# Where the seven-product feed-forwards begin: sums of x kept in PSUM, other orders on VectorE, ScalarE and GpSimd

### What is the reference?

```python
def rms_norm(x, g):
    y = xf * lax.rsqrt(jnp.mean(xf * xf, axis=-1, keepdims=True) + RMS_EPS)
    return y * g
def swiglu(x, w_gate, w_up, w_down):
    return (jax.nn.silu(x @ w_gate) * (x @ w_up)) @ w_down
x = x + 0.5 * swiglu(rms_norm(x, g), w_gate, w_up, w_down)    # FFN_DIM = 2816
```

### What was edited?

- The sums T1 to T4 are made in the four banks of `psb` (`t_bank(k)`), one after another, in the order T3, T1, T2, T4: ScalarE writes g x there, VectorE subtracts in place, ScalarE and VectorE take high and low part from there. The copies in SBUF go, and with them the waits of unit 2's first copies. The first down step waits for T4's last low instead.
- In feed-forwards 1 to 3 the scaled up tile and the product stay in the `psa` bank; TensorE's next use of that bank waits for the low (`bank_left`). In feed-forward 0 they stay in `ut`.
- VectorE does each low right behind its own sums; ScalarE scales T1 behind the second half's hidden tile; GpSimd splits pieces 0 and 1 of unit 1 before it subtracts for T1.
- In feed-forward 0 the bias table is one matmul and one copy, done behind the first gate/up step; the norm's second sum comes at (0, 1) and no longer at (1, 0); the last two normalisation lows come before the first reciprocal.

```diff
-BIAS_GROUPS = 4
+BIAS_GROUPS = 1
...
+    def bank_left(i, off, h):
+        n = 2 * off + h + 1
+        return [(gate_out, GP * i + n), (act_split, GU * i + n)] if i else [(up_out, GP * i + n)]
...
-            bank_free = [(up_out, GP * i + 2 * off + h - 1)]
+            bank_free = bank_left(i, off - 1, h)
...
-            if i == 0 and (off, h, k) in ((0, 1, 3), (1, 0, 1)):
-                pe_norm_sum(pe, N_FFN[i], 1 - h)
+            if i == 0 and (off, h, k) in ((0, 1, 3), (0, 1, 7)):
+                pe_norm_sum(pe, N_FFN[i], k // 4)
...
+            if (cc, q) == (0, 0):
+                pe.wait_ge(t_low, t_made(i, 4, KT - 1))
...
+    def act_x12(act, i):
+        act.wait_ge(x_upd, OUT_BASE[f"ffn{i}"])
+        act.wait_ge(n_std, 2 * (SUM_OF[N_FFN[i]] + 1))
+        for k in range(KT):
+            nc.scalar.activation(t_bank(k), x[:, 1, k, :], ACT.Copy, scale=gain_of(i, k)).then_inc(t_gain, 1)
+    def act_t1(act, i):
+        for k in range(KT):
+            act.wait_ge(t_diff, KT * i + k + 1)
+            act.wait_ge(t_low, t_made(i, 3, k))
+            nc.scalar.activation(t_bank(k), t1_sum[:, k, :], ACT.Copy, scale=gain_of(i, k)).then_inc(t_gain, 1)
+            nc.scalar.activation(t1_hi[:, k, :], t1_sum[:, k, :], ACT.Copy, scale=gain_of(i, k)).then_inc(t_hid, 1)
...
-        act_sums(act, i, 1)
+        act_x12(act, i)
         act_gate_up(act, i, 0, 0)
         act_sums(act, i, 3)
         act_gate_up(act, i, 0, 1)
+        act_t1(act, i)
...
+        for j in range(1 if i == 3 else 0, 2):
+            split_lo(pool, u0 + 1, j)
         pool.wait_ge(n_lo, 16 * (N_FFN[i] + 1))
...
         for k in range(KT):
             nc.gpsimd.tensor_tensor(t1_sum[:, k, :], x[:, 1, k, :], x[:, 0, k, :], ALU.subtract).then_inc(t_diff, 1)
-        for j in range(1 if i == 3 else 0, 3):
-            split_lo(pool, u0 + 1, j)
+        split_lo(pool, u0 + 1, 2)
...
+            nc.vector.scalar_tensor_tensor(out=t_bank(k), in0=x[:, 0 if t == 4 else 1, KT + k, :], scalar=gain_of(i, KT + k),
+                                           in1=t_bank(k), op0=ALU.mult, op1=ALU.subtract).then_inc(t_sum, 1)
```

More of the change, by code:

```diff
@@ L563, in t_made @@
     def t_made(i, t, k):
-        return 4 * KT * i + KT * (1, 3, 2, 4).index(t) + k + 1
+        return 4 * KT * i + KT * (3, 1, 2, 4).index(t) + k + 1
     def t_summed(i, t, k):
@@ L594, in steps_behind, with t_bank @@
         return range(first, first + STEPS[v][n])
+    def t_bank(k):
+        return psb[:, k, 0:HT]
     def bank_of(i, m, v):
@@ L632, in pe_product @@
         if earlier < 0:
-            pe.wait_ge(up_out, GP * (i + 1) - (1 if earlier < -2 else 0))
+            for s, n in bank_left(i, PLAIN - 1, (earlier + 4) // 2)[:1 if earlier % 2 == 0 and i else 2]:
+                pe.wait_ge(s, n)
         else:
@@ L695, in act_gate_up @@
         act.wait_ge(prod_done, n)
-        nc.scalar.activation(act_hi[:, off % 4, half(h)], ut[:, h, :], ACT.Copy).then_inc(act_hid, 1)
+        nc.scalar.activation(act_hi[:, off % 4, half(h)], up_of(i, h), ACT.Copy).then_inc(act_hid, 1)
     def act_item(act, i, v, item):
@@ L909, in dve_product @@
         dve.wait_ge(silu_done, n + 1)
-        nc.vector.tensor_tensor(ut[:, h, :], gt[:, h, :], ut[:, h, :], ALU.mult).then_inc(prod_done, 1)
-        dve_low(dve, i, off, h)
+        nc.vector.tensor_tensor(up_of(i, h), up_of(i, h), gt[:, h, :], ALU.mult).then_inc(prod_done, 1)
+        dve.wait_ge(act_hid, GU * i + 2 * off + h + 1)
+        nc.vector.tensor_tensor(act_lo[:, off % 4, half(h)], up_of(i, h),
+                                act_hi[:, off % 4, half(h)].bitcast(F32), ALU.subtract).then_inc(act_split, 1)
     def dve_sum(dve, i, t):
         for k in range(KT):
[L916 to L920, removed]
-            else:
-                dve.wait_ge(t_gain, 2 * KT * i + (KT if t == 2 else 0) + k + 1)
-            nc.vector.scalar_tensor_tensor(out=to, in0=first, scalar=gain_of(i, KT + k), in1=second, op0=ALU.mult,
-                                           op1=ALU.subtract).then_inc(t_sum, 1)
+            if t == 3:
+                dve.wait_ge(t_gain, 2 * KT * i + k + 1)
+            else:
+                dve.wait_ge(t_low, t_made(i, t // 2, k))
+            nc.vector.scalar_tensor_tensor(out=t_bank(k), in0=x[:, 0 if t == 4 else 1, KT + k, :], scalar=gain_of(i, KT + k),
+                                           in1=t_bank(k), op0=ALU.mult, op1=ALU.subtract).then_inc(t_sum, 1)
     def dve_sum_low(dve, i, t):
@@ L931, in dve_sum_low @@
                 dve.wait_ge(t_gain, 2 * KT * i + KT + k + 1)
[L932 to L939, removed]
+            lo, hi = {1: (t1_lo[:, k, :], t1_hi[:, k, :]), 2: (t2_lo[:, k, :], t2_hi[:, k, :]),
+                      3: (t3_lo[:, k, :], t3_hi[:, k, :]), 4: (sp_lo[:, k, half(1)], sp_hi[:, k, half(1)])}[t]
+            nc.vector.tensor_tensor(lo, t_bank(k), hi.bitcast(F32), ALU.subtract).then_inc(t_low, 1)
     def dve_u2(dve, i, v):
@@ L2275, in pe_bias @@
             n = RELS // BIAS_GROUPS
-            nc.tensor.matmul(psb[0:NH, q, 0:n], spare[0:BUCKETS, BIAS_COL:L_ROW.start], spare[0:BUCKETS, L_ROW.start + q * n:L_ROW.start + (q + 1) * n],
+            nc.tensor.matmul(psb[0:NH, 3, 0:n], spare[0:BUCKETS, BIAS_COL:L_ROW.start], spare[0:BUCKETS, L_ROW.start + q * n:L_ROW.start + (q + 1) * n],
                              start=True, stop=True).then_inc(out_mm, 1)
```

71 lines of the change are left out of this document (25 added, 46 removed).

### What does the profiler show before the change?

One profiled execution on the slowest core, in us unless ns is written; L12 is line 12 of the kernel. 1 busy time (PEld: TensorE's weight loads), 2 busy tenths in 40 slices (PEclk: granted clock), 3 DMA queues, 4 the chain that ended last, 5 costly groups with the idle time before them and its releaser, 6 DMA issues.

```text
span 2438.8 us, 42113 instructions
## 1 busy us (share of the span) xinstructions
PE 2316.8 (95%) x15472; PEld 2232.6 (92%) x15472; DVE 1378.6 (57%) x2774; ACT 964.5 (40%) x2026; POOL 1667.1 (68%) x1255
## 2 busy tenths in 40 slices
PE   4899999999999989999999899999999999999996
PEld 4899999998677989999998899999988898999996
DVE  5655555657333275555556655555567665555555
ACT  4333333333455343333334433333354353333334
POOL 3688888655334558888864588888652167888883
PEclk8899999999999989999999999999999999999998
DMA  3122222335433112222221222222251212222221
GB/s 133 46 85 96 79 78 86 89 133 172 147 109 111 64 51 87 93 82 79 78 87 46 85 83 95 79 79 87 70 173 57 76 53 72 85 96 78 79 78 44
DMA packets 72571, 213.41 MB, mean 88 GB/s; under 512 B 7408, under 2 KB 21520, under 8 KB 71216
## 3 DMA queue, kind: packets, MB, share of 16 engines
q1 hardware_dynamic: 72368, 210.71, 26.7%
HBM read 192.38 MB, written 18.30 MB: 86 GB/s over the span
## 4 chain that ended last, share of the span: by engine, by line
PE 79%; DVE 8%; ACT 4%; issue 4%; POOL 4%; DMA 1%; SPq 0%; DVEq 0%; ACTq 0%; POOLq 0%
PE psa L400 14%; PE psa L402 14%; PE psa L401 14%; PE psb L400 9%; PE psb L401 9%; PE psb L402 9%; PE psa L1384 2%; DVE split L481 1%; PE psa L1424 1%; PE psb L1404 1%; PE psb L1456 1%; DVE spare L923 1%; POOL wa L387 1%; PE psb L1392 1%; POOL wb L824 1%
## 5 line engine op out<-in xcount | busy, mean ns | idle before, releaser
L400 PE MATMUL psa<-split,wa 128*128 128x320 f32 (+1 forms) x1824 | 575.6, 316 | 53.0 <-DVE work L899 22.2
L401 PE MATMUL psa<-split,wa 128*128 128x320 f32 (+1 forms) x1824 | 567.8, 311 | 0.0
L402 PE MATMUL psa<-split,wa 128*128 128x320 f32 (+1 forms) x1824 | 567.4, 311 | 0.0
L400 PE MATMUL psb<-acts,wb 128*128 128x320 f32 x1408 | 442.4, 314 | 38.1 <-DVE xs L1025 19.0
L1025 DVE SCALAR_TENSOR_TENSOR xs<-psb,xs 128x320 f32<-128x320 f32 x720 | 347.6, 485 | 190.6 <-PE psb L402 190.6
L401 PE MATMUL psb<-acts,wb 128*128 128x320 f32 x1408 | 441.3, 313 | 0.0
L402 PE MATMUL psb<-acts,wb 128*128 128x320 f32 x1408 | 440.2, 313 | 0.0
L719 ACT ACTIVATE wa<-wa_sum 128x512 fp32r<-128x512 f32 x240 | 150.4, 627 | 689.1 <-POOL wa_sum L847 374.6
L400 PEld LDWEIGHTS psa<-split,wa 128*128 128x128 f32 x1824 | 348.5, 191 | 61.4 <-issue 19.3
L824 POOL TENSOR_TENSOR wa<-wa_sum,wa 128x512 fp32r<-128x512 f32 x240 | 311.3, 1297 | 105.5 <-ACT wa L719 94.6
L401 PEld LDWEIGHTS psa<-split,wa 128*128 128x128 f32 x1824 | 348.7, 191 | 1.0 <-issue 0.2
(11 more groups left out here) (259 smaller groups left out, 4667.9 us busy)
## 6 DMA issues: line engine op xcount, KB each, us to landing
raw<-in_w SPq DMA_DIRECT2D x310, 512.0 KB, 3.8
xs<-park SPq DMA_DIRECT2D x4, 1280.0 KB, 5.6
work<-in_c_latT SPq DMA_DIRECT2D x8, 512.0 KB, 3.7
work<-in_c_lat SPq DMA_DIRECT2D x8, 512.0 KB, 4.8
xs<-in_x SPq DMA_DIRECT2D x2, 1280.0 KB, 8.5
park<-xs SPq DMA_DIRECT2D x1, 2560.0 KB, 8.5
park<-xs SPq DMA_DIRECT2D x2, 1280.0 KB, 5.0
y_out<-xs SPq DMA_DIRECT2D x8, 320.0 KB, 3.2
```

The source lines that it names most:

```text
L400: nc.tensor.matmul(ps, w[0], xx[1], start=first, stop=False)
L401: nc.tensor.matmul(ps, w[1], xx[0], start=False, stop=False)
L402: return nc.tensor.matmul(ps, w[0], xx[0], start=False, stop=last)
```

### How long did it take before?

| | |
|---|---|
| three runs | 2436.85, 2439.05, 2440.0 us |
| the profiled execution | 2440.63 us, its span 2438.8 us |
| granted TensorE clock, mean | 0.979 of full speed |
| busy of the span: TensorE, VectorE, ScalarE, GpSimd | 95%, 57%, 40%, 68% |
| mean share of the DMA engines | 26.7% |

### What happened to the run time?

The kernel now needs 1.6% less time.

| | before | changed |
|---|---|---|
| runs (median, lowest to highest) | 2437.99 us (2436.85 to 2440.0, four) | 2399.11 us (2398.42 to 2400.92, four) |
| profiled execution, its span | 2440.63, 2438.8 us | 2398.42, 2396.6 us |
| granted TensorE clock, mean | 0.979 | 0.986 |

The ratio is 0.9839, with a 95% interval of 0.9827 to 0.9852: 39 us or 1.6% faster, far beyond the 0.2% that can be told from no change. The forecast was 2408 with a range of 2396 to 2420.

The account below looks back on a forecast made before the run. TensorE, busy 95% of the span, was taken to wait for VectorE at feed-forward entries, where VectorE and GpSimd take turns on two-SBUF-input operations. Entry savings of 13.1, 6.4, 6.1 and 6.8 us took 2440.6 to 2408, range 2396 to 2420.

Parts of the forecast that it names:

- VectorE's PSUM forms: Sums and lows of x with one PSUM input: 0.46 us per sum and 0.40 per low.
- Rival 2: Entries: PSUM forms, handovers or GpSimd's moved splits cost more; 2420, about 2417 by the skill's figure; chance 0.2.
- Feed-forward 0: Its entry: T4's last low at 70.1 instead of 83.13, product 6 at 79.9 against 93.0, so -13.1 us.
- A: End of the first half's low in a feed-forward's entry; predicted at 866.4 in feed-forward 1.
- E: End of the second half's low in a feed-forward's entry, predicted at A + 6.1.
- From E to T4: VectorE's chain from the second half's low to T4's last low: 16.5 us, against 21.0 before.
- The eight down steps: Down steps behind T4's last low: 48 matmuls take 9.8 us after gaps over 3 us, 8.7 after shorter ones.
- rival 1: Entries of feed-forwards 1 to 3: shorter chain, gaps about 1 to 3 us, down steps at 2.4 GHz; 2397; chance 0.2.
- The rest moving along unchanged: After each entry: GpSimd's later splits come earlier by about the same, so the rest of each feed-forward moves along unchanged.
- GpSimd's order: Unit 1's earlier splits delay normalisation lows 4.5 us in feed-forward 0, 4.1 in 1; step (1,0) gets weights by 30.6, not 43.3.
- Rival 3: First down step of each feed-forward: the new wait for T4 becomes the bound; 2446 or more; chance 0.03.
- Rival 4: Units after the entry: GpSimd's chain is the bound, so the gain does not reach the end; about 2430; chance 0.04.

Follow-up runs that it names:

- e3_sums_sbuf: The changed kernel with T1 to T4 made in one SBUF tile instead of `psb`, plus the one wait this needs: 2432.18 us, ratio 0.9968.
- e1_pool_old: The changed kernel with GpSimd's old order in all four feed-forwards (splits of unit 1 behind its subtraction for T1): 2397.22 us, ratio 0.9820.
- e7_ffn0_norm_old: The changed kernel with feed-forward 0's norm in the old order (second norm sum at (1, 0), first reciprocal before the last two lows): 2405.91 us, ratio 0.9856.
- e5_product6: The changed kernel with the eight down steps of unit 1 behind product 6 of unit 2 instead of product 2: 2383.43 us, ratio 0.9765.
- e6_orders_only: The kernel before with only the new orders of VectorE and ScalarE, sums still in SBUF: 2438.84 us, ratio 0.9994.

### Why was the prediction right, and where its sizes were off?

**The mechanism was right.** In feed-forward 1 the signs named beforehand are there: sums and lows of x at 0.4 to 0.5 us each with none near 1.5, the first product at 850.6, 13.1 us after the start (before, 14.5), one gap in front of the first down step, product 6 at 45.0 us (about 47 was named; 64.2 and 65 in feed-forward 0). In feed-forward 0 two of VectorE's operations, a low and a square, are stretched to 2.6 and 2.7 us. `e3_sums_sbuf` shows the cause by itself, where the prediction could only argue it from which rows were stretched.

**VectorE's PSUM forms: right.** 1.92 us for four sums and 1.67 for four lows give steps of 0.46 and 0.40, as taken. By the Trainium skill, "VectorE: DVE Perf Modes", TRN2 errata, each would cost 65 ns more than from SBUF, an estimate from its 58 and 120 cycles; the measurement decides against it for this shape: four lows take 1.67 us from PSUM and 1.69 from SBUF in `e3_sums_sbuf`, four sums 1.92 and 1.93. Rival 2, with 2417 by that figure and 2420 in all, did not come.

**Feed-forward 0 and A, E: right.** T4's last low ends at 69.2 (predicted 70.1), the entry is 13.9 us shorter (predicted 13.1). In feed-forward 1, A is 14.6 us after the start, as predicted, and E is A + 6.0 (predicted 6.1).

**From E to T4: 0.9 us too long.** In feed-forward 1 it took 15.6 us instead of 16.5. The first down step comes 0.7 to 0.8 us sooner than predicted in each of the four, 3.0 us in all. One step of the working failed there. It was that the third Silu waits until E + 6.5 for ScalarE, with 1.9 us for T2's high parts. These took less:

```profile
862.65 1.39 ACT L774 ACTIVATE spare_r<-psb 128x320 fp32r<-128x320 f32 x4
864.03 0.47 ACT L708 ACTIVATE work<-work 128x320 f32<-128x320 f32 x1
```

The Silu starts at E + 5.9, not 6.5; the remaining 0.3 us is in the steps behind it.

**The eight down steps: the largest miss.** The term was 9.8 us behind gaps of over 3 us, and 8.7 behind shorter ones. In feed-forwards 1 to 3 the gaps were 4.16, 3.10 and 2.20 us (predicted 4.9 in the first, 2.9 in the last), and the steps took 8.59, 7.11 and 8.65. The length of the gap alone does not set what follows: `e1_pool_old` had gaps of 2.14, 3.31 and 2.11 us and 7.1 us behind each of them, where the change had 8.65 behind 2.20, and `e7_ffn0_norm_old` had 9.9 and 8.7 behind two gaps of 4.16 and 7.1 behind 2.19. The 8.7 for feed-forward 3 had no row behind it, so that it fits the 8.65 is luck. Against the terms of the sum the down steps are 0.1, 1.2, 2.7 and 0.1 us shorter, 4.1 in all. With the 3.0 of the chain that is 7.1 us: the entries gave 39.5 and not 32.4. This is part of what rival 1, at 2397, had said: the clock partly stays up. Its condition did not come: the third Silu still follows T2's high parts, T4's lows come 0.9 us sooner and not 2, and one of three stretches of down steps ran at 2.4 GHz throughout. That the time lies so near 2397 is therefore in part luck.

**The rest moving along unchanged: 2.7 us off,** the remainder of the 9.8 us between 42.2 and 32.4. In unit 3 of feed-forward 1 a gap of 2.4 us and a half-clock stretch after it became one of 1.8 without. The 3.4 us behind that gap, in the kernel before and then in the changed one:

```profile
939.00:942.40 3.40, 3.29 (x12) 3.32 (x13) 1.75 (x4) 0.96 (x2) 2.00 (x3) 0.51 0.79 225
```

```profile
915.80:919.20 3.40, 3.39 (x23) 3.40 (x24) 2.04 (x5) 0.96 (x2) 2.23 (x2) 1.00 0.60 210
```

12 matmuls at a clock of 0.51 and 23 at 1.00: with the shorter gap that is 2.1 of the 2.7 us.

**GpSimd's order: priced, but not weighed.** The slip in the normalisation lows came as predicted (4.1 us in feed-forward 1, measured 8.01 instead of 3.71). What was to be had in return, that step (1,0) of feed-forward 0 gets its weights by 30.6, does not pay for it: in `e1_pool_old` TensorE waits 5.9 us for them, and that entry is still 1.9 us shorter. The prediction should have said that this part works against the rest.

**Rivals 3 and 4.** Rival 3 was right that T4's last low holds back the first down step, by 7.0, 4.2, 3.1 and 2.2 us, and that this is a price of the change: `e5_product6` buys it back. It was as far from the point where it decides for slower as was said. Rival 4 did not come: the gain reached the end.

### What carries over to other kernels?

When VectorE operations with two SBUF inputs are two to three times as long wherever GpSimd runs, moving them about may only shift the stretching (`e6_orders_only`): try one of the two inputs in an idle PSUM bank; here four sums fell from 5.06 to 1.92 us. And where a buffer's new use adds a wait, first look for work behind the waiting instruction that does not need it and let it pass: 14 to 18 us for two numbers here.

### What was not expected of the hardware?

- ScalarE takes 1.39 us for four high parts from PSUM (steps of about 0.32) when they follow one another, against 1.91 for four scalings of x by the gain from SBUF to SBUF. The two differ in where they read and in the scaling; which of them makes the difference is not shown.
- A PSUM input costs VectorE nothing at 128 x 320 in float32 against two SBUF inputs while GpSimd is idle: 1.67 and 1.69 us for four.
- The clock behind gaps of like length differs. In front of the down steps a gap of 3.1 us was followed by 48 matmuls at full speed and one of 2.2 by a stretch at 1.2 GHz; and in latent attention, untouched by the edits, nearly the same gaps went with 6.1 us more in one kernel's execution than in another's. Each kernel has one trace, so whether this belongs to the kernel or to the execution is not known. A few microseconds won before such a place can be lost in it, so with this kernel shortened entries are a surer sign than the end time. What decides the clock is left open.
